# Causal masks of attention scores: from VectorE's minimum on the probabilities to mask products on TensorE

**Profiler page.** One profiled execution on the slowest core, in us unless ns is written; L12 is line 12 of the kernel. 1 busy time (PEld: TensorE's weight loads), 2 busy tenths in 40 slices (PEclk: granted clock), 3 DMA queues, 4 the chain that ended last, 5 costly groups with the idle time before them and its releaser, 6 DMA issues. The chain is left out here.

```text
span 3475.3 us, 47427 instructions
## 1 busy us (share of the span) xinstructions
PE 3240.1 (93%) x16464; PEld 2286.1 (66%) x16464; DVE 1891.7 (54%) x3210; ACT 1122.5 (32%) x1536; POOL 1383.4 (40%) x1273
## 2 busy tenths in 40 slices
PE   8999999796977999999999999999799999959998
PEld 5777777682824666666666666665488888848876
DVE  4333333262615877777777778777345433435554
ACT  4222222141411455555454555555311211111011
POOL 1000000133332888888888888989300000000000
PEclk9999999897986999999999999999899999979999
DMA  5333334399997113232222323210311121066664
GB/s 180 134 128 127 131 138 152 141 383 370 380 354 166 34 44 80 50 74 56 68 59 64 65 59 68 57 36 10 137 49 49 61 84 48 33 188 203 191 209 152
DMA packets 240077, 435.54 MB, mean 125 GB/s; under 512 B 63588, under 2 KB 107717, under 8 KB 237804
## 3 DMA queue, kind: packets, MB, share of 16 engines
q1 hardware_dynamic: 215827, 361.61, 34.0%
q0 software_dynamic: 20768, 68.17, 5.1%
q10 hardware_dynamic: 3310, 3.60, 0.4%
HBM read 314.39 MB, written 119.08 MB: 125 GB/s over the span
## 5 line engine op out<-in xcount | busy, mean ns | idle before, releaser
L1004 DVE TENSOR_REDUCE at_max_parts<-at_mx 128x1 f32<-128x512 f32 x896 | 609.0, 690 | 93.2 <-PE at_mx L1096 81.8
L940 ACT ACTIVATE at_probs<-at_st,at_gap 128x1024 f32<-128x1024 f32 x448 | 498.4, 1115 | 392.5 <-PE at_st L1123 390.1
L906 POOL TENSOR_TENSOR at_pair_sum<-at_probs 128x1024 f32<-128x1024 f32 x224 | 539.7, 2409 | 93.3 <-ACT at_probs L940 66.1
L1142 PE MATMUL at_o_ps<-at_probs,at_v 128*64 128x512 f32 (+3 forms) x2304 | 496.8, 570 | 1.6 <-DVE at_probs L1014 1.6
L1096 PE MATMUL at_mx<-at_k_one,at_q_top 71*128 71x512 f32 (+3 forms) x1152 | 465.6, 407 | 28.2 <-DMA at_q_one<-scratch_q_parts 15.6
L1122 PE MATMUL at_st<-at_q_all,at_k_all 128*128 128x512 f32 (+3 forms) x1152 | 450.4, 391 | 6.0 <-ACT at_probs L944 4.4
L1123 PE MATMUL at_st<-at_q_one,at_k_one 67*128 67x512 f32 (+3 forms) x1152 | 440.5, 383 | 0.0
L1142 PEld LDWEIGHTS at_o_ps<-at_probs,at_v 128*64 128x64 f32 x2304 | 178.1, 139 | 271.5 <-issue 234.0
L1096 PEld LDWEIGHTS at_mx<-at_k_one,at_q_top 71*128 71x128 f32 x1152 | 221.9, 193 | 137.9 <-issue 40.3
L907 POOL TENSOR_TENSOR at_quad_sum<-at_pair_sum 128x512 f32<-128x512 f32 x224 | 302.1, 1349 | 17.6
L93 PE MATMUL ga_acc<-ga_h_high,ga_w_high 128*128 128x512 f32 x768 | 299.9, 390 | 1.7 <-DVE ga_h_low L1395 1.7
(11 more groups left out here) (317 smaller groups left out, 5304.1 us busy)
## 6 DMA issues: line engine op xcount, KB each, us to landing
dc_pages<-in_cache_k_dram SPq DMA_DIRECT2D x128, 256.0 KB, 6.6
dc_pages<-in_cache_k_dram POOLq DMA_DIRECT2D x128, 256.0 KB, 5.3
dc_pages<-in_cache_v_dram SPq DMA_DIRECT2D x128, 256.0 KB, 8.6
dc_pages<-in_cache_v_dram POOLq DMA_DIRECT2D x128, 256.0 KB, 5.4
scratch_h_t<-pj_h_t SPq DMA_DIRECT2D x8, 2048.0 KB
scratch_q_parts<-pj_stage SPq DMA_DIRECT2D x32, 512.0 KB, 3.4
scratch_k_parts<-pj_stage SPq DMA_DIRECT2D x32, 512.0 KB, 2.8
at_k_all<-scratch_k_parts SPq DMA_DIRECT2D x64, 256.0 KB, 4.8
```

The source lines that it names most:

```text
L906: chain.link(nc.gpsimd.tensor_tensor(pair, first, second, ALU.add))
L940: nc.scalar.activation(probs[:, s % RING], st[:, s % 2], ACT.Exp, bias=bias).then_inc(exp_done, 1)
L1004: nc.vector.tensor_reduce(max_parts[:, b % AHEAD, t, c:c + 1], mx[:, n % 2, 0:width], AX_X, ALU.max).then_inc(bank_done, 1)
L1142: last = nc.tensor.matmul(o_ps[half * HD:(half + 1) * HD, b % 2, at:TILE], v[:, h % 2, 4 * c + own], probs[:, s % RING, half, at:TILE], st ...
```

**Starting point.**

| what | value |
|---|---|
| median of 3 runs | 3476.16 us (3474.84 to 3476.51) |
| profiled execution, its own time | 3476.87 us |
| span of its records | 3475.3 us |
| TensorE matmuls busy | 3240.1 us (93%) |
| VectorE busy | 1891.7 us (54%) |
| ScalarE busy | 1122.5 us (32%) |
| GpSimd busy | 1383.4 us (40%) |
| scores in `st` | 1083.3 to 2448.3 us of the span |

**Reference program.**

```python
s = einsum('bqhd,bkhd->bhqk', q, k) * ATTN_SCALE
s = s + (F_query - F_key)            # cumulative log-forget
s = where(k_pos <= q_pos, s, -inf)   # the causal mask
p = softmax(s, axis=-1)
out = einsum('bhqk,bkhd->bqhd', p, v)
```

**Modification.** The minimum on VectorE and its semaphore are gone. On the diagonal each half gets a third product into the same PSUM region: the identity times a mask of 0 and -1e30, accumulated on the scores before the exponential reads them. It has 128 columns; in the first row of blocks of each head, the second half has 256, and its scores and exponential are widened to all 512 columns there, in place of clearing 128 columns of the probabilities. VectorE's order of the remaining work is written without the mask's places.

```diff
@@ ScalarE, exps
-                    at = (2 * (s % 2) + half) * P
+                    at = 0 if j == 0 and s % 2 == 0 else (2 * (s % 2) + half) * P
@@ GpSimd, setup and sums
-            nc.gpsimd.memset(keep_t[:], KEEP).then_inc(tri_ready, 1)
+            nc.gpsimd.memset(tri_t_raw[:], 0.0).then_inc(tri_ready, 1)
...
-            nc.gpsimd.affine_select(out=keep_t[:], in_=keep_t[:], compare_op=ALU.is_ge, fill=0.0, base=0,
-                                    pattern=[[1, P]], channel_multiplier=-1).then_inc(tri_ready, 1)
+            nc.gpsimd.affine_select(out=tri_t_raw[:], in_=tri_t_raw[:], compare_op=ALU.is_ge, fill=-BIG, base=-P,
+                                    pattern=[[1, 2 * P]], channel_multiplier=-1).then_inc(tri_ready, 1)
...
-                if on_diagonal(n):
-                    pool.wait_ge(mask_done, 2 * block_of[n] + 2)
@@ VectorE
+            link(nc.vector.tensor_copy(tri_t[:], tri_t_raw[:]))
...
-            def mask(s):
-                b = block_of[s // 2]
-                dve.wait_ge(exp_done, s + 1)
-                for half in range(2):
-                    own = 2 * (s % 2) + half
-                    blk = probs[:, s % RING, half, own * P:(own + 1) * P]
-                    if row(b) == 0 and own == 1:
-                        nc.vector.memset(probs[:, s % RING, half, 0:P], 0.0)
-                    last = nc.vector.tensor_tensor(blk, blk, keep_t[:], ALU.min)
-                last.then_inc(mask_done, 1)
...
             for g in range(NGROUP):
+                units = units_in(g)
                 needed = unit_base[starting(g + 1)[-1] + 1] if starting(g + 1) else 0
-                waiting = [b for b in starting(g + 1)]
-                for place in range(STEPS * 2 + 1):
-                    for k in units_after(g, place):
-                        if waiting and k >= needed:
-                            for b in waiting:
-                                combine(b)
-                            waiting = []
+                for k in units:
+                    if k < needed:
                         unit(k)
-                    s = STEPS * g + (place - 4) // 2
-                    if place >= 4 and place % 2 == 0 and on_diagonal(s // 2):
-                        mask(s)
-                for b in waiting:
+                for b in starting(g + 1):
                     combine(b)
-                for s in range(STEPS * g + STEPS - 1, STEPS * g + STEPS):
-                    if on_diagonal(s // 2):
-                        mask(s)
+                for k in units:
+                    if k >= needed:
+                        unit(k)
                 join_after(g)
@@ TensorE, scores
-                at = 0 if c < j else own * P
+                wide = j == 0 and own == 1
+                at = 0 if c < j or wide else own * P
                 out = st[:, s % 2, half, at:TILE]
                 nc.tensor.matmul(out, k_all[h % 2][:, keys], q_all[:, b % AHEAD, at:TILE], start=True, stop=False)
-                last = nc.tensor.matmul(out, k_one[h % 2][0:KR, keys], q_one[0:KR, b % AHEAD, at:TILE], start=False, stop=True)
+                last = nc.tensor.matmul(out, k_one[h % 2][0:KR, keys], q_one[0:KR, b % AHEAD, at:TILE], start=False, stop=(c < j))
+                if c == j:
+                    cols = slice(0, 2 * P) if wide else slice(P, 2 * P)
+                    last = nc.tensor.matmul(st[:, s % 2, half, at:(own + 1) * P], ident_r[:], tri_t[:, cols], start=False, stop=True)
@@ TensorE, weigh
-                if c == j:
-                    pe.wait_ge(mask_done, 2 * b + s % 2 + 1)
```

More of the change, by code:

```diff
@@ L637, in phase_attend @@
     SPREAD_READY = 5
-    MASKS_READY = 8
+    MASKS_READY = 9
     NO_MAX = -3.0e38
-    KEEP = 3.0e38
     def head(b):
@@ L737, in phase_attend @@
         tri = m.sb("tri", [P, TILE])
-        keep_t = m.sb("keep_t", [P, P])
+        tri_t_raw = m.sb("tri_t_raw", [P, 2 * P])
+        tri_t = m.sb("tri_t", [P, 2 * P], F32R)
         ident_r = m.sb("ident_r", [P, P], F32R)
@@ L772, in phase_attend @@
         exp_done = m.sem("exp_done")
-        mask_done = m.sem("mask_done")
         pv_done = m.sem("pv_done")
```

**Forecast.** The prediction took TensorE to bound the attention stage: 31 us for products (about 30, plus about 1 for widened scores) - 6 from VectorE - 7 absorbed in waits = 18 us slower, 3494 us, range 3481 to 3507 us.

**Effect.** About level: a run takes 0.3% less time than it did.

The change made the kernel faster: 3464.01 us (median of 6 runs, 3461.35 to 3470.68) against 3475.5 us for the kernel before beside it, a ratio of 0.997 with a 95% interval of 0.9957 to 0.9983: 11.5 us, or 0.3%. The forecast was 3494 us, slower.

The account below looks back on a forecast made before the run.

Parts of the forecast that it names:

- TensorE bounds the stage, VectorE has slack: Attention stage: TensorE busy 196.72 and 196.79 of 200 us in two stretches, VectorE about 155 us.
- What comes back from VectorE, 6 us: TensorE's waits for VectorE's joined sums shrink as VectorE runs lighter and no mask stalls its queue: 6 us back.
- TensorE's listed wait for the joined sums: TensorE's recorded waits for sums that VectorE makes, 11.5 us, which should shrink; 6 us counted for that.
- The masked probabilities: TensorE's recorded waits for them are only 1.4 us, so removing the masks frees nothing directly.
- The price of one product, 0.12 us, and 30 us for all if fully paid: TensorE's queue: a 128-column product between wide ones costs about 0.12 us, 256 of them about 30 us.
- What of the products falls into waits, 7 us: Second diagonal step: products can fall into TensorE's waits for the exponential two steps back, 7 us.
- The way to the other side: Waits for exponential and sums meet the 31 us bill; about 3472 us; chances: 0.14 within 0.2%, 0.1 faster beyond.

**Why the prediction was wrong.**

**The main cause.** The change is a gain of 11.5 us because taking the 256 minimums off VectorE gave TensorE back 20.4 us (the kernel with neither minimums nor 248 of the products took 3454.8 us, the one before 3475.2 us), while the mask products took only 9.2 us of that (3464.0 against 3454.8 us). Most of the 20.4 us is time in which TensorE stood still for work that VectorE had queued behind a minimum. With the matmuls of those two kernels' traces laid over each other, outside the stretches at the lower clock, the kernel before loses 11.5 us before the matmuls that fill banks of `mx`, which need the maximum of an older bank; 5.3 us before the products for the denominators, which need sums that VectorE joins; and 3.0 us before the products with the values, which need the masked probabilities themselves (2.0 us are made up again between). Two runs bear it out: 256 such minimums on idle data, with nobody waiting for them, cost 41 us when put into VectorE's queue of the kernel after (3504.9 us; in its trace most of it in another group of each head than before, where GpSimd's sums then ran beside them); and with maxima that read 128 columns in place of up to 512 the minimums cost 6.2 us in place of 20.4 (3449.2 against 3443.0 us).

**TensorE bounds the stage, VectorE has slack: true of the average, false where the change acts.** VectorE was busy 155 of 200 us over the stretch, but 14.59 of 15.60 us in the first group of three quads of the sixth head, which has two diagonals. The minimums were not spread over the stage; they all sit on diagonals, where TensorE's own matmuls are narrow and VectorE's maxima are not. That is the step that failed first.

**What comes back from VectorE, 6 us: it is 20.4 us, and the maxima stood in it at nothing.** The 6 us were a share of TensorE's listed wait for the joined sums, and that part was about right: the wait fell from 11.5 to 7.2 us, with one wait at the very end of the stage kept (8.4 us, then 7.2 us), and the laid-over traces give 5.3 us. The masked probabilities were put at nothing for a listed wait of 1.4 us and cost 3.0 us. What was left out is the wait for the maxima, 11.5 us, and what the lower clock after such stops adds. The matmul's own list showed 6 to 7 us of waits for the maxima, since most of them are booked with the weight load, which stands first in TensorE's queue (35.1 us in 162 waits, part of it under a matmul that was still running). In the view of the units' line, which has both, the wait reads 46.7 us before, 33.5 us with neither minimums nor 248 of the products, and 23.7 us after: the last step is products that fill such waits.

**The price of one product, 0.12 us, and 30 us for all if fully paid: right.** The ends of wide matmuls stand 0.34 us apart across a mask product and 0.23 us without. The Trainium skill, "TensorE: Matmul & The Clock Gate", section "Back-to-back issue gap", says that the spacing is set by weight load and matmul together and gives about 81 ns for 128 columns; by that the 248 would be an estimated 20 us. The measured 0.11 us is a third above it, and the measurement decides.

**What of the products falls into waits, 7 us: right in kind, mis-sized.** The 7 us were waits for the exponential on the second step of a diagonal. Of 248 x 0.11 = 27 us only 9.2 us were paid, so 18 us were absorbed. In the kernel before, adding the products on top of the minimums cost 5 us (3480.4 us, by its interval 0 to 10 us). On a diagonal TensorE waits for the exponential and for maxima, and a product that runs in such a wait is free; with maxima of 128 columns, where the second kind of wait is nearly gone, the products still cost only 7.9 us.

**The way to the other side was named and held unlikely.** It was that most products fall into waits for the exponential, the wait for the joined sums vanishes, and VectorE's freedom gives a few microseconds more, 3472 us. Its first part came, with the waits for maxima filled as well. Its second did not: the joined sums gave about 5 us and not 11.5. The gain came from the maxima, which it did not name, and went past it, to 3464 us.

**The clock.** In the trace of the kernel before, the granted clock fell three times inside the stage, each time in the first group of a head, after TensorE had been stopped; the stretch ahead of the first fall, and the fall:

```profile
1436.72:1444.70 7.98, 6.89 (x30) 5.05 (x30) 7.84 (x18) 4.67 (x7) 5.58 (x8) 1.00 0.39 99
1444.70:1451.50 6.80, 6.80 (x26) 4.36 (x26) 5.88 (x11) 3.07 (x6) 5.95 (x7) 0.50 0.00 0
```

(Length; busy TensorE, weight loads, VectorE, ScalarE, GpSimd; granted clock.) TensorE was busy 6.89 of 7.98 us, and then ran at 0.50, its lower level of 1.2 GHz, for 6.8 us. A first group with such a dip took 17.5 us, the sixth head's without one 15.6 us: 1.9 us each, some 6 us of that profiled execution; laid over the trace of the kernel with neither minimums nor products, the three stretches lose 8.2 us. Neither the trace after nor that with neither has a dip between 1115 us and the last scores, and nor has any of the three with maxima of 128 columns. The sixth head's first group had the same stop (TensorE busy 6.91 of its first 8.00 us) and no dip, so a stop does not always bring one. That the dips come from the stops, and so from the minimums, is argued from their place and was not tried by itself; each kernel was profiled once, so how much of the 20.4 us they are is open.

**What to carry to other kernels.**

An engine's average busy share over a stage says little about the few places where a change acts: cut the trace at those places, here the groups with diagonals, and see which engine is full there. A small operation in an in-order queue costs what stands behind it, so look for waits on the next user of that queue, and among the weight loads' waits as well as the matmuls'; what they cost is read by laying two traces over each other. Work added to the bounding engine is paid only where its queue is full; on a step where it waits anyway, price it by leaving it out in a run.

**What the runs showed of the hardware.**

The same 128 x 128 minimum on VectorE took 0.22 us alone and 1.34 us beside a GpSimd sum that ended 0.15 us before it (median 0.28 us and longest 2.49 us of the 256, mean 0.71 us of the 254 listed in the stage). The Trainium skill, "SBUF — State Buffer", section "SBUF: two separate sides", says that VectorE and GpSimd share a pair of ports by an exclusive lock, which a VectorE operation with two inputs in SBUF needs against a GpSimd operation that reads there, and that the loser waits for the whole instruction. This trace agrees: the minimum ended 0.15 us after the sum, less than the 0.22 us that it takes alone. So a wait can protect: with GpSimd waiting for the masks a pair of minimums took 0.48 us, and with the minimums on idle data and nobody waiting the pairs at the same place took 1.30 and 1.58 us.
